# Decoder layer on eight cores: order of the row loads at the start of the second phase, and the residual in eight loads

### What is the reference?

```python
def _swiglu(x, w_in, w_out):
    a, u = jnp.split(x @ w_in, 2, axis=-1)
    return (jax.nn.silu(a) * u) @ w_out

h = _layer_norm(ALPHA * h + 0.5 * _swiglu(h, ffn1_w_in[i], ffn1_w_out[i]), ln1_g[i], ln1_b[i])
mix = _token_mix(h, ...)      # attention, HGRN2, gates
h = _layer_norm(ALPHA * h + mix, ln2_g[i], ln2_b[i])
h = _layer_norm(ALPHA * h + 0.5 * _swiglu(h, ffn2_w_in[i], ffn2_w_out[i]), ln3_g[i], ln3_b[i])
h = h + jax.nn.sigmoid(h @ ple_w_gate[i]) * (p[i] @ ple_w_proj[i])
```

### Which lines change?

In the second phase SyncE issues weights of steps 4 to 6, then in turn the rows of units 4, 5, 6 and the weights of steps 7, 8, 9, and then the position tables and the rest; before, the rows of unit 5 and later ones came behind the tables and the weights of steps 10 and on. ScalarE issues the residual as eight loads of 512 KB, one at each of steps 9 to 16, in place of one of 4 MB at step 9, and GpSimd waits for all eight before it scales the first tile.

```diff
+MORE_G = G_SLOTS + 3
+
@@ SyncE
-            for at in range(RAW_SLOTS, RAW_RING):
+            for at in range(RAW_SLOTS, RAW_SLOTS + 3):
                 load_step(at)
-                if at == G_SLOTS + 2:
-                    load_g(G_SLOTS)
+            for n in range(G_SLOTS, MORE_G):
+                load_g(n)
+                load_step(RAW_SLOTS + 3 + n - G_SLOTS)
             side.loads(sp)
-            for at in range(RAW_RING, len(STEPS)):
+            for at in range(RAW_SLOTS + 3 + MORE_G - G_SLOTS, len(STEPS)):
                 load_step(at)
                 what, n = STEPS[at - MORE_OUT]
-                if what == "out" and n > G_SLOTS:
+                if what == "out" and n >= MORE_G:
                     load_g(n)
@@ ScalarE
-                if at == X_AGAIN:
-                    made(act, LAST_PAIR, P6)
-                    act.dma_start(acc[:, :, :], K.x_dram).then_inc(acc_ready, 16)
+                if X_AGAIN <= at < X_AGAIN + TT:
+                    t = at - X_AGAIN
+                    if t == 0:
+                        made(act, LAST_PAIR, P6)
+                    act.dma_start(acc[:, t, :], K.x_dram[:, t, :]).then_inc(acc_ready, 16)
@@ GpSimd
-            pool.wait_ge(acc_ready, 16)
+            pool.wait_ge(acc_ready, 16 * TT)
```

### What does the profiler show before the change?

The page is one execution under the profiler, slowest core; times in us unless marked ns, Lnnn a source line. Parts: engine busy times, 40 slices in busy tenths (PEclk is TensorE's granted clock), DMA queues, the critical chain, the costliest instruction groups (busy, mean ns, idle before and its releaser), DMA issues.

```text
span 1351.2 us, 17294 instructions; the slowest of 8 cores (1344.8 to 1351.2 us)
## 1 busy us (share of the span) xinstructions
PE 1328.1 (98%) x6618; PEld 1106.5 (82%) x6618; DVE 713.2 (53%) x948; ACT 582.3 (43%) x879; POOL 374.1 (28%) x279
## 2 busy tenths in 40 slices
PE   8999999999999999999999999999999999989997
PEld 7888888888888778888887988988888888867886
DVE  5745444544454255568675324324543442288996
ACT  5433333333334233367775324223532121376885
POOL 0555556555654033001005423222132000020000
PEclk9999999999999999999999999999999999999999
DMA  7231232222223884476954213113511012399990
GB/s 231 65 111 64 77 94 94 61 81 94 94 73 99 250 272 141 159 239 210 295 180 154 79 48 110 63 48 113 180 40 39 32 59 82 143 309 327 335 343 38
DMA packets 65440, 186.59 MB, mean 138 GB/s; under 512 B 8016, under 2 KB 18128, under 8 KB 65232
## 3 DMA queue, kind: packets, MB, share of 16 engines
q1 hardware_dynamic: 65216, 181.31, 41.0%
q10 hardware_dynamic: 144, 4.19, 1.0%
HBM read 173.42 MB, written 12.06 MB: 137 GB/s over the span
## 4 chain that ended last, share of the span: by engine, by line
PE 90%; DVE 4%; DMA 3%; ACT 1%; issue 1%; POOL 0%; SPq 0%; ACTq 0%; DVEq 0%
PE bank L1246 23%; PE bank L161 18%; PE bank L162 18%; PE bank L163 17%; PE bank L2654 2%; PE bank L2658 2%; PE bank L2655 2%; DMA ffn_lo_raw<-g_rows 2%; DVE hT_lo L2316 1%; PE bank L2227 1%; PE bank L2240 1%; DVE w_lo L2316 1%; PE bank L2201 1%; DMA ffn_x<-in_xT 1%; PE bank L1649 1%; PE bank L253 1%
## 5 line engine op out<-in xcount | busy, mean ns | idle before, releaser
L144 DVE TENSOR_TENSOR w_lo<-w_raw,w_hi 128x1024 fp32r<-128x1024 f32 x104 | 132.0, 1275 | 156.3 <-ACT w_hi L1184 124.8
L161 PE MATMUL bank<-w_hi,hT_hi 128*128 128x512 f32 x480 | 189.8, 395 | 2.9 <-DVE hT_lo L934 2.9
L163 PE MATMUL bank<-w_hi,hT_lo 128*128 128x512 f32 x480 | 187.1, 390 | 0.0
L162 PE MATMUL bank<-w_lo,hT_hi 128*128 128x512 f32 x480 | 186.9, 389 | 0.0
L1246 PE MATMUL bank<-hT_hi,w_hi 128*128 128x512 f32 (+2 forms) x448 | 160.3, 358 | 0.0
L1246 PE MATMUL bank<-hT_lo,w_hi 128*128 128x512 f32 (+2 forms) x448 | 158.2, 353 | 0.0
L1246 PE MATMUL bank<-hT_hi,w_lo 128*128 128x512 f32 (+2 forms) x448 | 157.5, 351 | 0.0
L161 PEld LDWEIGHTS bank<-w_hi,hT_hi 128*128 128x128 f32 x480 | 90.2, 188 | 21.5 <-issue 3.7
L163 PEld LDWEIGHTS bank<-w_hi,hT_lo 128*128 128x128 f32 x480 | 90.1, 188 | 19.2
L162 PEld LDWEIGHTS bank<-w_lo,hT_hi 128*128 128x128 f32 x480 | 90.2, 188 | 17.7
L1246 PEld LDWEIGHTS bank<-hT_hi,w_hi 128*128 128x128 f32 x448 | 84.4, 188 | 14.9 <-issue 4.6
(11 more groups left out here) (367 smaller groups left out, 2894.1 us busy)
## 6 DMA issues: line engine op xcount, KB each, us to landing
w_raw<-in_units SPq DMA_DIRECT2D x168, 512.0 KB, 5.1
ffn_out_raw<-in_units SPq DMA_DIRECT2D x50, 512.0 KB, 5.1
acc<-in_units SPq DMA_DIRECT2D x36, 512.0 KB, 14.4
more_raw<-in_units SPq DMA_DIRECT2D x36, 512.0 KB, 13.6
g_rows<-ffn_tiles SPq DMA_DIRECT2D x44, 256.0 KB, 3.9
ffn_lo_raw<-g_rows SPq DMA_DIRECT2D x22, 256.0 KB, 6.6
ffn_lo_raw<-g_rows SPq DMA_DIRECT2D x44, 128.0 KB, 4.2
acc<-in_x ACTq DMA_DIRECT2D x1, 4096.0 KB, 17.6
```

The lines of the kernel that those rows point to most:

```text
L144: dve.tensor_tensor(self.lo[:, ring_slot(u), :], self.raw_place(u)[0], self.hi[:, ring_slot(u), :].bitcast(F32), ALU.subtract).then_inc(se ...
L161: pe.matmul(out, s_hi, m_hi, start=start and x == 0, stop=False, skip_group_check=onto)
L162: pe.matmul(out, s_hi, m_lo, start=False, stop=False, skip_group_check=onto)
L163: last = pe.matmul(out, s_lo, m_hi, start=False, stop=stop and x == n - 1, skip_group_check=onto)
```

### How long did it take before?

| what | value |
|---|---|
| time, median of 3 runs | 1357.01 us (1354.71 to 1357.95) |
| the profiled execution's own time | 1353.49 us |
| its span, slowest core (core 2) | 1351.2 us |
| spans of cores 0 to 7 | 1344.8, 1349.2, 1351.2, 1345.0, 1349.7, 1347.5, 1349.3, 1348.3 us |
| granted TensorE clock | 0.997 to 1.000 of full speed |
| TensorE busy | 1328.1 us, 98% of the span |
| VectorE, ScalarE, GpSimd busy | 713.2, 582.3, 374.1 us |
| TensorE's waits for `hT_lo`, 440 to 600 us, cores 0, 1, 2, 4, 5 | 0, 1.4, 2.9, 1.2, 0 us |
| DMA share of core 2 in 440:450, 450:460, 460:480, 480:500, 500:520 | 0.55, 1.02, 0.85, 0.98, 0.46 |
| loads of g rows of 256 KB, median to landing | 6.6 us |

### What was expected?

The prediction took TensorE to bound the kernel, busy except for two waits of 1.40 and 1.50 us. Removing them gains core 2 2.9 us and the slowest core about 2.5 us, giving 1354.5 us, range 1351 to 1358.

### What happened to the run time?

The kernel needs nearly the same time, 0.39% less.

| what | before | after |
|---|---|---|
| time, median | 1357.01 us (1354.71 to 1357.95) | 1351.67 us (1350.62 to 1351.87, 5 runs) |
| ratio after to before, 95% interval | | 0.9961 [0.9947, 0.9975] |
| span, slowest core of the profiled execution | 1351.2 us (core 2) | 1349.6 us (core 1) |
| TensorE's waits for `hT_lo` of g rows, cores 0 to 7 | 0, 1.4, 2.9, 0, 1.2, 0, 2.6, 0.7 us | none on any core |

The kernel became faster by 5.3 us, 0.39%, with an interval of 3.4 to 7.2 us.

A forecast was written before the change was run, and what follows sets the result against it.

The forecast's parts named there:

- The wait at unit 5: Second phase, core 2: TensorE's 1.40 us wait at 467.96 us goes, as unit 5's rows, issued near 450.1 us, land near 454 us.
- The wait at unit 10: Second phase, core 2: TensorE's 1.50 us wait at 496.90 us goes; with 512 KB pieces a row load takes under 10 us.
- Nothing new at the end: GpSimd's later scaling, from near 520 us, ends near 544 us, before the first accumulation at 557.7 us; no delay reaches the end.
- The sum: Whole kernel: core 2 gains 2.9 us, core 4 at 1349.7 us lost 1.2 us; slowest core gains about 2.5 us, 0.2%.
- the 0.3% band: Whole kernel's time: within 0.3% of before, chance 0.70; faster by over 0.3% had 0.22, slower by over 0.3% 0.08.

### Why was the prediction right in direction and short in size?

**The cause.** The time fell because TensorE no longer waits for loads of g rows in the second phase. In the profiled execution before, five of eight cores waited 0.7 to 2.9 us there in all; in four profiled executions with both parts of the change or with the eight loads in a burst, no core of any waited. The waits came from two things ahead of the rows: weights and tables issued before them in their own queue, and the residual, whose one 4 MB load moved in packets of 32 KB, about one for each 2 KB packet of the rows. TensorE is busy 98 to 99% of the span, and the waits come through to the end: among the cores that were granted 0.83 of full clock from 10 to 20 us in the profiled executions of before and after, those that didn't wait for rows took 1346.5 to 1348.6 us and those that did 1348.3 to 1351.2 us.

**The wait at unit 5: right.** The prediction put it down to seven weight loads and the position table ahead of the rows, and expected those rows near 454 us with the new order. Its own figures, 2.3 MB at 260 GB/s from 450.1 us on, give 459 us. They were used at 454.3 to 459.0 us, where TensorE needs them near 466 us. With the new order alone that wait was gone on all cores too.

**The wait at unit 10: right that the residual made it, wrong how.** The prediction counted traffic, 4 MB at a time against 1.3 MB per unit. Its forecast of the row load held: under 10 us, and those of unit 10 took 3.7 to 5.9 us. But with all eight loads issued in one burst the traffic is as dense (249 and 305 GB/s in 480 to 490 and 490 to 500 us on one core, against 311 and 251 GB/s with one load), and no core waited; the longest row load beside it took 12.0 us. What differs is the packets. One 4 MB load with 32 KB in a row per partition goes as 128 packets of 32 KB, the eight loads by tile as 1024 of 4 KB. With the one load, 33 packets of the residual and 32 of the rows' queue moved in 4 us on one core; the large ones took 1.8 us each, and the first row load issued behind the residual took 12.6 to 18.4 us. It can end as late as the residual does (at 497.99 us against 497.8 us on one core). The Trainium skill, "DMA: Bandwidth & Descriptors", section "Queues, rings and completion order", states that a DMA engine takes turns between queues and drains a whole packet of one before it switches. By that rule each small packet of the rows waits for a large one of the residual, and the trace agrees with its 33 packets against 32, some microseconds behind the issue of the residual. It agrees also with the residual in eight loads cut by partition: it still has 128 packets of 32 KB, 145 of its packets moved for 146 of the rows' queue in 22 us, and TensorE waited 19.7 to 25.1 us. There the large packets were slower too, about 4.6 us each, and the residual took 42 to 49 us in all, which made the wait so long.

**Nothing new at the end: right, with less room than said.** The rows of unit 7, now behind a burst of weights and tables, were expected near 469 us and were used at 471.1 to 475.2 us, needed near 476 us. GpSimd, which scales the residual only when the eighth piece is in, ended 8.6 us ahead of VectorE's first accumulation on the slowest core, and not some 14 us. Neither was late.

**The sum: the step that missed.** The prediction took the waits of the slowest core in the profiled execution, 2.9 us, less what the next cores keep, and came to a gain of 2.5 us. Measured were 5.3 us (3.4 to 7.2), so the ratio fell outside the 0.3% band that the prediction gave seven chances in ten; the time itself, 1351.67 us, lies within its range of 1351 to 1358 us. In a second timing the gain was 3.1 us (2.2 to 4.1), nearer to the 2.5 us, so part of the first figure may be chance. Two things were missing in that term.

- A wait costs more than its length once the clock falls behind it. A wait of 2.68 us in a repeat of the kernel before cost 4.3 us, counted by the matmuls missing in the stretch. With the new order but one load, one of 3.70 us cost 7.0 us: TensorE's clock was granted at 0.72 in the 10 us behind it, with matmuls 0.43 us apart, the level of 1.2 GHz, where 0.23 us is that of 2.4 GHz. Waits of 0.75 to 1.82 us left the granted clock at 1.00 in the stretches that were looked at. The Trainium skill, "TensorE: Matmul & The Clock Gate", section "HAM oscillation — how this bites in real kernels", says that a wait for a DMA can set the array back to its lower clock; the two traces agree.
- The waits differ between executions, and one profiled execution is a draw. The kernel before ran from 1351.8 to 1357.6 us in one timing, and had medians of 1357.0, 1353.7 and 1354.4 us in three; the changed kernel had 1351.7 and 1351.9 us in two. The profiled execution before, 1353.49 us, was faster than the five timed ones, 1354.71 us and up, and had no wait above 1.82 us. The prediction took the gain of this mild execution from the median of the longer ones; taken from its own 1353.49 us, it gives 1351.0 us, close to the measured 1351.67 us. That the longer executions had longer waits with a fallen clock behind them wasn't traced, but the granted clocks point to it: 9 of 53 executions of the kernel before had a core at 0.994 or below over the span, and so had 5 of 6 with the new order and one load, whose profiled execution had waits of up to 3.7 us; of 39 executions with the residual in eight loads by tile, in turn or in a burst, none had.

**The parts aren't a sum.** The eight loads in the order of before gave a ratio of 0.9988 [0.9978, 0.9998]. The new order with one load gave 1.0026 [1.0014, 1.0038]: it takes away the wait at unit 5 and lengthens that at unit 10 to as much as 3.7 us, since the residual then goes out only 1.1 us or less ahead of the rows of unit 10, and no longer 1.6 to 2.8 us. The prediction had treated the two waits as apart. What the order adds once the residual is in pieces is open: timed side by side the full change was 1.8 us below the pieces alone, with an interval from 4.2 us below to 0.6 us above.

**What is left.** With the waits gone the slowest core is set mostly at the start. After the change, core 2 was granted 1.000 of full clock over the span and took 1345.2 us, and core 1 was granted 0.996 and took 1349.6 us; neither waits in the second phase. In 10 to 20 us the two clocks were 1.00 and 0.66.

### What carries over to other kernels?

Beside small loads that a busy engine waits for, look at the packets of a large load on another queue: cut it so that its runs are about as short as those of the small ones (4 KB beside 2 KB here), and don't only ask how many bytes are ahead. Price a wait of TensorE with the clock behind it, by counting the matmuls in the stretch, and take its size from several executions and all cores. When two parts of a change shift the issue times of each other's loads, judge them together: here one part alone was slower than none.

### What did the runs show of the hardware?

- The first load of 256 KB issued behind one of 4 MB on another queue took 12.6 to 18.4 us; issued just ahead of it (by 0.7 and 0.2 us) it took 2.7 and 5.1 us.
- Two busy queues moved about as many packets, whatever their size: 33 of 32 KB and 32 of 2 KB in 4 us on one core with the 4 MB load, 591 of the residual and 564 of the rows' queue in 12 us with the eight in a burst. In the first microseconds behind the issue of the 4 MB load the other queue had fewer (14 to 45).
- The 4 MB residual took 14.9 to 18.6 us as one load in the kernel before, 225 GB/s and more. The Trainium skill, "DMA: Bandwidth & Descriptors", section "Rules for kernel authors", advises at least 1 MiB per DMA for bandwidth; eight loads of half that size, 3.7 to 8.6 us each beside the other traffic of the changed kernel, lost nothing here that the end shows.
- Cut into loads of 16 partitions with 32 KB each, the same 4 MB kept the DMA engines busy (share 1.0 to 1.2) at only 116 to 150 GB/s, where one load over 128 partitions had 269 to 329 GB/s for the whole core in 480 to 490 us on the cores looked at. A packet of 32 KB took about 4.6 us there and 1.8 us in the one load. Why, no run here shows.
